# Sums of the queries' squares: one packed product for four units instead of a product after every unit

## The chip, the cores and the metric

The kernel runs on one core of a Trainium2 chip. The metric is device time in microseconds (us). Engines: PE (TensorE, matrix products; PEld is its loading of the stationary operand), DVE (VectorE), ACT (ScalarE), POOL (GpSimd) and SP (SyncE, which issues most of the DMAs).

## The reference, cut to what matters

One inference step of one layer for 256 prompt tokens and 32 sample tokens (8 sequences of 4 new tokens). Its middle part projects the normalized input and normalizes each query head over its 64 elements:

```python
h  = rms(x); z = h @ w_in                       # one projection for everything
qa = rope(rms_norm(qa.reshape(b, t, 8, 64), q_norm_a), pos)   # DSA queries, 8 heads
qb = rope(rms_norm(qb.reshape(b, t, 8, 64), q_norm_b), pos)   # MoBA queries, 8 heads
rms_norm(x, g) = x * rsqrt(mean(x*x, axis=-1) + EPS) * g
```

After it come an indexer (scores, and the 64 best keys of each query), two attentions (MoBA, which at these lengths is causal attention, and DSA, over the chosen keys), the gates, and a second SwiGLU.

## The kernel before, in words

All matrix products with weights are made of three passes in a reduced fp32 form (`whi*nhi`, `whi*nlo`, `wlo*nhi`, lines 1192 to 1194). A weight unit is 128 output columns by 8 blocks of 128 input rows: 24 products of 288 tokens. ACT splits each unit's high part (`whi`, L615), DVE its low part (`wlo`, L852), four units ahead of PE.

The projection is a loop over 32 slots `u`, written out on every engine in one fixed order. Slot `u` holds unit `u` on PE; between the units PE does the small products of the attention. DVE evicts the unit from PSUM (L1095 for queries, keys and values, L1097 for the gates) and then does what is due in that slot. Units 8 to 11 are the MoBA queries (`U_QB`), 12 to 15 the DSA queries (`U_QA`); a unit holds two heads.

The queries' mean squares go this way. ACT squares the evicted unit (L798) into one of two buffers `act_tmp`. PE, one slot later and behind the next unit, multiplies the squares (stationary, 128 tokens or 32) with a selector of 8 columns (moving), three products per unit (L1426); they accumulate in one PSUM bank for the four units of a kind, with tokens in rows and heads in columns. In `POWER_SLOT` (13 for MOBA, 17 for DSA) DVE adds EPS (`qms`, L1089) and POOL raises to the power -0.5 (`rq`, L595). DVE needs MoBA's `rq` first in slot 16, in `attend(8)`: it waits for it at line 998 and negates it in L999 (`rq_neg`), ahead of all else that it does in that slot. PE expands `rq` for the sample rows (L1433) in `EXPAND_SLOT` (17 and 21).

POOL also turns the queries (rotary). Three slots behind a unit it multiplies by the cosine (L576), waits for DVE's product with the sine (L1105, in the same slot), and adds it (L579). Behind the last unit of a kind it copies the sample queries (L567, two copies). Within a slot POOL does the rotation, then the copies, then the power. The halves that the rotation swaps are moved by SP's DMAs (L487).

From slot 11 on there are attention steps: 0 to 7 are the indexer's (PE logits L1320, ACT Relu L740, DVE sums L1031), 8 to 15 MoBA's, 16 to 23 DSA's (DVE logits with mask and maximum L1011, ACT exponential L744, DVE scaling L1046, PE transposition L1351). From slot 15 DVE also searches the best keys (L982, L986). Steps 8 and 9 stand in slot 16, 10 and 11 in slot 18, 12 and 13 in slot 20; each is transposed on PE one slot later.

Of the kernel before, what the change touches and what calls it, by code (L numbers as in the profile page):

```python
# [24 lines left out]
ALU = mybir.AluOpType  # L25
ACT = mybir.ActivationFunctionType
AX = mybir.AxisListType.X

P = 128
EPS = 1e-6  # L30
# [6 lines left out]
NS_TOK = N_SEQ * N_NEW  # L37
# [4 lines left out]
HD = 64  # L42
HEADS = 8
# [17 lines left out]
C_EXPT = C_EXP + 2 * P  # L61
C_HSEL = C_EXPT + 2 * NS_TOK
C_QSEL = C_HSEL + HEADS
C_ALL = C_QSEL + 2 * 4 * HEADS


IDX, MOBA, DSA = 0, 1, 2
# [2 lines left out]
def head_of(kind, block, half):  # L70

    return block + 4 * half if kind == MOBA else 2 * block + half


def shape_constants():

    c = np.zeros((P, C_ALL), np.float32)
    half = HD // 2
    inv = (np.float32(ROPE_THETA) ** (-np.arange(half, dtype=np.float32) / np.float32(half))).astype(np.float32)
    pos = np.concatenate([np.arange(NP_TOK), np.tile(PAST + np.arange(N_NEW), N_SEQ)]).astype(np.float32)  # L80
    ang = (pos[None, :] * inv[:, None]).astype(np.float32)
    c[:, C_COS:C_COS + N] = np.tile(np.cos(ang), (4, 1))
    c[:, C_SIN:C_SIN + N] = np.tile(np.concatenate([-np.sin(ang), np.sin(ang)]), (2, 1))
    p = np.arange(P)
    c[p, C_ID + p] = 1.0
    c[:, C_BLK:C_BLK + P] = (p[:, None] // HD == p[None, :] // HD) / HD
    c[:, C_ONE:C_ONE + P] = 1.0 / D
    keys = np.arange(2 * P)
    c[:, C_CAUSAL:C_CAUSAL + 2 * P] = np.where(keys[None, :] <= P + p[:, None], 0.0, NEG)
    b, t = np.arange(NS_TOK) // N_NEW, np.arange(NS_TOK) % N_NEW  # L90
    c[:NS_TOK, C_MASKS + PAST:C_MASKS + NK_S] = np.where(
        (b[:, None] == b[None, :]) & (t[None, :] <= t[:, None]), 0.0, NEG)
    rb, rh, rt = p // 32, p % 32 // N_NEW, p % N_NEW
    for g in range(2):
        e = (b[:, None] == 4 * g + rb[None, :]) & (t[:, None] == rt[None, :])
        c[:NS_TOK, C_EXP + g * P:C_EXP + (g + 1) * P] = e
        c[:, C_EXPT + g * NS_TOK:C_EXPT + (g + 1) * NS_TOK] = e.T
    c[:, C_HSEL:C_HSEL + HEADS] = rh[:, None] == np.arange(HEADS)[None, :]
    for kind in (MOBA, DSA):
        for m in range(4):  # L100
            for half in range(2):
                c[half * HD:(half + 1) * HD, C_QSEL + ((kind - 1) * 4 + m) * HEADS + head_of(kind, m, half)] = 1.0 / HD
    return c


# [95 lines left out]
TOK_SLOT, SCORE_SLOT = 10, 15  # L201
ROT_DELAY = 3
N_ROOTS = 2
POWER_SLOT, EXPAND_SLOT = {13: MOBA, 17: DSA}, {17: MOBA, 21: DSA}
HALF_HD = HD // 2
SEARCH_SLOT, SEARCH_STEPS = 15, 2

# [20 lines left out]
def build(nc, a, o):  # L228
# [3 lines left out]
    with ctx:  # L232
        sems = {}

        def sem(name):
            sems[name] = ctx.enter_context(nc.semaphore(name))
            return sems[name]
# [3 lines left out]
        def sb(name, shape, dt=F32, at=None):  # L241
            size = int(np.prod(shape[1:])) * (2 if dt == BF16 else 4)
            where = here[0] if at is None else at
            t = nc.alloc_sbuf_tensor_at(name, shape, dt, offset=where)
            if at is None:
                here[0] += -(-size // 32) * 32
            return t, where

        def new(name, shape, dt=F32):
# [18 lines left out]
        ahi, _ = sb("ahi", [P, 4, N], F32R, at=blk(4))  # L268
        alo, _ = sb("alo", [P, 4, N], F32R, at=blk(16))
        gates, _ = sb("gates", [P, 16, N], at=blk(20))  # L270
        kv, _ = sb("kv", [P, 5, N], at=blk(36))
        roots, _ = sb("roots", [P, N_ROOTS, N], at=blk(16))
        masksb, _ = sb("masksb", [NS_TOK, NK_S], BF16, at=blk(43))
# [79 lines left out]
        (tok_T, tok_ready, va2_ready, wi_ready, wexp_ps, wexp_ready) = [sem(s) for s in  # L353
            "tok_T tok_ready va2_ready wi_ready wexp_ps wexp_ready".split()]

        (qms_ready, rq_ready, rq_ps, rcol_ready, minus_half) = [sem(s) for s in
            "qms_ready rq_ready rq_ps rcol_ready minus_half".split()]

        keys_apart, keys_twice = sem("keys_apart"), sem("keys_twice")

# [41 lines left out]
        def index_among(u, those):  # L402
            return those.index(u)
# [202 lines left out]
        def _(act):  # L606
# [108 lines left out]
            def evict(m):  # L715

                n = m - 8
                act.wait_ge(probsT_done, n + 1)
                if n >= 2:
                    act.wait_ge(pv_done, n - 1)  # L720
                else:
                    act.wait_ge(score_ps, 2)
                if step_kind(m)[1] == 2:
                    nc.scalar.activation(probsT[:, n % 2, 0:256], ps[2 + n % 2][:, 0:256], ACT.Copy)
                    nc.scalar.activation(probsT[0:NS_TOK, n % 2, 256:384], ps[2 + n % 2][0:NS_TOK, 256:384],
                                         ACT.Copy).then_inc(probsT_ready, 1)
                else:
                    nc.scalar.activation(probsT[:, n % 2, :], ps[2 + n % 2][:, :], ACT.Copy).then_inc(probsT_ready, 1)
# [33 lines left out]
            for u in range(U_END):  # L762
                for m in STEPS_OF_SLOT.get(u, []):
                    if m >= 10:
                        evict(m - 2)
                for m in STEPS_OF_SLOT.get(u, []):
                    attend(m)
                if u == TOK_SLOT:
                    for t in range(3):
                        r = P if t < 2 else NS_TOK  # L770
                        act.wait_ge(tok_T, t + 1)
                        nc.scalar.activation(tok[0:r, t, :], ps[(2, 3, 0)[t]][0:r, 0:T_ALL], ACT.Copy).then_inc(tok_ready, 1)

                    act.wait_ge(z_final, index_among(U_KB, ROTATED) + 1)
                    act.wait_ge(keys_apart, 32)
                    for name, b, w in (("k_a", 0, HD), ("kidx", 1, HD), ("k_b", 2, P), ("v_b", 3, P), ("v_a", 4, HD)):
                        act.dma_start(o[name], kv[0:w, b, :]).then_inc(out_done, 16)
                split_hi(vp + u + AHEAD)
                for m in STEPS_OF_SLOT.get(u, []):
                    outputs_hi(m - 2)  # L780
                if u == 0:
                    preload(ACT.Sqrt)
                    root(1)
                if u - 1 in NORMED:
                    i = index_among(u - 1, NORMED)
                    act.wait_ge(zms_done, i + 1)
                    if i >= N_ROOTS:
                        act.wait_ge(z_final, index_among(NORMED[i - N_ROOTS], ROTATED) + 1)
                    nc.scalar.activation(roots[:, i % N_ROOTS, :], ps[5][:, 0:N], ACT.Sqrt, bias=eps_col[:, 0:1]).then_inc(zroot_ready, 1)
                    if i == len(NORMED) - 1:  # L790
                        preload(ACT.Exp)
                if u in SCALED:
                    i = index_among(u, SCALED)
                    z = zloc[u]
                    act.wait_ge(z_ready, u + 1)
                    if i >= 2:
                        act.wait_ge(zms_done, i - 1)
                    nc.scalar.activation(act_tmp[:, i % 2, 0, :], z, ACT.Square).then_inc(zsq_ready, 1)  # L798
                    act.wait_ge(zsq_ready, i + 1)
                    r = HD if u == U_KAI else P  # L800
                    nc.scalar.activation(z[0:r], z[0:r], ACT.Copy, scale=gains[0:r, GAIN_OF[u]:GAIN_OF[u] + 1]).then_inc(zg_ready, 1)
            evict(N_STEPS - 2)
            evict(N_STEPS - 1)
            preload(ACT.Sigmoid)
# [34 lines left out]
        def _(dve):  # L839
# [223 lines left out]
            for u in range(U_END):  # L1063
# [20 lines left out]

                if u in POWER_SLOT:
                    kind = POWER_SLOT[u]
                    dve.wait_ge(zms_done, len(NORMED) + 4 * kind)
                    for r, c0, c1 in ((P, 0, 2 * HEADS), (NS_TOK, 2 * HEADS, 3 * HEADS)):
                        ins = nc.vector.tensor_scalar(qms[0:r, kind - 1, c0:c1], ps[Q_BANK[kind]][0:r, c0:c1], EPS, None, ALU.add)  # L1089
                    ins.then_inc(qms_ready, 1)  # L1090
                dve.wait_ge(unit_done, vp + u + 1)
                bank = ps[z_bank(u)]
# [83 lines left out]
        def _(pe):  # L1176
# [222 lines left out]
            for u in range(U_END):  # L1399
# [14 lines left out]
                    two_units(vp, (ps[z_bank(0)], ps[z_bank(1)]), KB - 1, KB, between=1)  # L1414
                elif u > 1:
                    unit(vp + u, ps[z_bank(u)], normed)
                if u - 1 in SCALED[len(NORMED):]:
                    i = index_among(u - 1, SCALED)
                    k, j = divmod(i - len(NORMED), 4)
                    bank = ps[Q_BANK[k + 1]]  # L1420
                    pe.wait_ge(zsq_ready, i + 1)
                    if k == 0 and j == 0:
                        pe.wait_ge(zroot_ready, len(NORMED))
                    for t in (0, 2, 1):
                        r = P if t < 2 else NS_TOK
                        ins = nc.tensor.matmul(bank[0:r, t * HEADS:(t + 1) * HEADS], act_tmp[:, i % 2, 0, t * P:t * P + r],  # L1426
                                               c_(C_QSEL + (4 * k + j) * HEADS, HEADS), start=j == 0 and t == 0, stop=j == 3 and t == 1)
                    ins.then_inc(zms_done, 1)
                if u in EXPAND_SLOT:
                    k = EXPAND_SLOT[u] - 1  # L1430
                    pe.wait_ge(rq_ready, 2 * k + 2)
# [97 lines left out]
```

## Time and profile before

| | |
|---|---|
| runs | 636.57 us median of 3 (635.41 to 637.0) |
| profiled execution | 636.13 us, span 634.5 us, mean granted clock 1.000 |
| PE | 626.0 us busy (99%) |
| DVE | 415.3 us busy (65%) |
| ACT | 296.2 us busy (47%) |
| POOL | 136.8 us busy (22%) |
| projection and attention (slots 0 to 31) | about 220 to 370 us of the span |

Times in rows are microseconds from the start of the span. The row of a timeline has start, duration, engine, line, operation, what it writes and reads, and how many are merged. A product's end is modelled, so durations of neighbours on PE overlap; the distance of two starts is what a product takes of PE. An fp32 product that is not in the reduced form shows as two passes, and a transposition as one. Busy shares are averages over stages with different limits.

### The profile page before, as it was taken

What the parts mean: (1) busy time and instruction counts of PE and PEld (TensorE: products, weight loads), DVE (VectorE), ACT (ScalarE), POOL (GpSimd) and SP (SyncE); (2) the same over time, 40 slices, a digit from 0 to 9 for tenths busy, and PEclk for the clock granted to TensorE, in tenths of its full rate; (3) what the DMA queues carried; (4) which work ended last, traced back from release to release, by engine and by line L of the source; (5) the groups of instructions that cost most, each with busy time, mean ns of one, the idle gap of its engine ahead of it and who ended that gap; (6) DMA issues with size and microseconds to landing.
All of it is one profiled execution on the core that took longest, in us unless ns stands there. A gap on an engine that the chain in (4) does not pass through costs nothing.

```text
span 634.5 us, 13060 instructions
## 1 busy us (share of the span) xinstructions
PE 626.0 (99%) x4810; PEld 607.7 (96%) x4810; DVE 415.3 (65%) x747; ACT 296.2 (47%) x480; POOL 136.8 (22%) x195
## 2 busy tenths in 40 slices
PE   8999999999999999999999999999999999999998
PEld 5999999999999998888889899999999999999998
DVE  5765656566555478599999849877666656574441
ACT  6653434344434345554544657454434344443330
POOL 1577775000011116464300000360000000000000
DMA  8777766545545546643232425535455455556530
GB/s 327 261 224 222 223 219 220 171 152 160 187 149 177 185 153 188 219 138 99 97 129 73 133 68 166 171 130 174 158 167 165 159 171 156 168 157 196 171 106 20
DMA packets 34907, 104.79 MB, mean 165 GB/s; under 512 B 6064, under 2 KB 8752, under 8 KB 34864
## 3 DMA queue, kind: packets, MB, share of 16 engines
q1 hardware_dynamic: 30432, 97.98, 47.4%
q0 software_dynamic: 3616, 4.73, 2.6%
q10 hardware_dynamic: 816, 1.51, 0.7%
q8 instruction: 27, 0.44, 0.3%
q14 instruction: 16, 0.13, 0.1%
HBM read 100.21 MB, written 1.70 MB: 161 GB/s over the span
## 4 chain that ended last, share of the span: by engine, by line
PE 83%; DVE 7%; DMA 2%; ACT 2%; SPq 2%; issue 1%; POOL 1%; ACTq 0%; POOLq 0%
PE ps L1192 26%; PE ps L1194 26%; PE ps L1193 26%; DVE wlo L852 2%; SPq L487 1%; DMA x<-in_x 1%; DVE acc L1031 1%; DVE probs L1046 1%; PE ps L1320 1%; DVE acc L986 1%; PE ps L1382 1%; DVE probs L1011 1%; PE ps L1392 1%; DVE tmp L1105 1%; PE ps L1351 1%
## 5 line engine op out<-in xcount | busy, mean ns | idle before, releaser
L852 DVE TENSOR_TENSOR wlo<-raw,whi 128x1024 fp32r<-128x1024 f32 (+2 forms) x180 | 217.3, 1211 | 120.9 <-ACT whi L615 120.6
L1192 PE MATMUL ps<-nhi,whi 128*128 128x288 f32 (+1 forms) x944 | 283.3, 300 | 1.9 <-DVE nlo L879 0.8
L1193 PE MATMUL ps<-nlo,whi 128*128 128x288 f32 (+1 forms) x944 | 278.5, 295 | 0.0
L1194 PE MATMUL ps<-nhi,wlo 128*128 128x288 f32 (+1 forms) x944 | 277.6, 294 | 0.0
L615 ACT ACTIVATE whi<-raw 128x1024 fp32r<-128x1024 f32 (+2 forms) x180 | 181.2, 1029 | 123.3 <-PE ps L1194 110.2
L1192 PEld LDWEIGHTS ps<-nhi,whi 128*128 128x128 f32 (+1 forms) x944 | 176.6, 187 | 7.0 <-issue 3.0
L1194 PEld LDWEIGHTS ps<-nhi,wlo 128*128 128x128 f32 (+1 forms) x944 | 177.4, 188 | 0.0
L1193 PEld LDWEIGHTS ps<-nlo,whi 128*128 128x128 f32 (+1 forms) x944 | 176.9, 187 | 0.3
L1192 PE MATMUL ps<-hhi,whi 128*128 128x288 f32 x336 | 99.5, 296 | 0.0
L1193 PE MATMUL ps<-hlo,whi 128*128 128x288 f32 x336 | 99.1, 295 | 0.0
L1194 PE MATMUL ps<-hhi,wlo 128*128 128x288 f32 x336 | 98.8, 294 | 0.0
L684 ACT ACTIVATE act_tmp<-act_tmp 128x288 f32<-128x288 f32 (+1 forms) x44 | 19.6, 445 | 111.4 <-DVE act_tmp L914 111.4
L1194 PEld LDWEIGHTS ps<-hhi,wlo 128*128 128x128 f32 x336 | 63.3, 188 | 0.0
L1193 PEld LDWEIGHTS ps<-hlo,whi 128*128 128x128 f32 x336 | 63.1, 188 | 0.0
L1192 PEld LDWEIGHTS ps<-hhi,whi 128*128 128x128 f32 x336 | 63.0, 187 | 0.0
L914 DVE TENSOR_TENSOR act_tmp<-ps,rstd 128x288 f32<-128x288 f32 (+1 forms) x44 | 20.1, 456 | 49.7 <-PE ps L1194 49.7
L534 POOL TENSOR_TENSOR act_tmp<-x 128x288 f32<-128x288 f32 x8 | 6.2, 773 | 193.0 <-DVE x L1163 97.9
L692 ACT ACTIVATE hhi<-tmp 128x288 f32 (+2 forms) x44 | 19.6, 444 | 35.1 <-DVE tmp L924 35.1
L744 ACT ACTIVATE probs<-probs,nmax 128x256 f32<-128x256 f32 (+1 forms) x32 | 14.2, 444 | 17.6 <-DVE nmax L1011 17.6
L554 POOL DMA_DIRECT2D kt<-in_cache_kidx_a x32 | 16.8, 526 | 21.5 <-issue 20.1
L879 DVE SCALAR_TENSOR_TENSOR nlo<-x,gains,nhi 128x288 fp32r<-128x288 f32 (+1 forms) x24 | 16.7, 713 | 6.9 <-ACT nhi L651 6.9
L651 ACT ACTIVATE nhi<-x,gains 128x288 fp32r<-128x288 f32 (+1 forms) x24 | 12.2, 529 | 19.1 <-DVE x L954 15.6
(184 smaller groups left out, 673.1 us busy)
## 6 DMA issues: line engine op xcount, KB each, us to landing
raw<-in_weights SPq DMA_DIRECT2D x164, 512.0 KB, 3.5
raw<-in_weights SPq DMA_DIRECT2D x16, 384.0 KB, 3.3
raw<-in_weights SPq DMA_DIRECT2D x4, 256.0 KB, 6.1
kt<-in_cache_kidx_a POOLq DMA_DIRECT2D x32, 32.0 KB, 3.1
kt<-in_cache_k_b POOLq DMA_DIRECT2D x16, 64.0 KB, 3.3
kt<-in_cache_k_a POOLq DMA_DIRECT2D x32, 32.0 KB, 3.1
vb_pg<-in_cache_v_b POOLq DMA_DIRECT2D x16, 64.0 KB, 3.1
cst<-in_constants ACTq DMA_DIRECT2D x1, 948.0 KB, 7.7
```

The lines of the kernel that those rows point to most:

```text
L554: nc.gpsimd.dma_start(dst, a[name][bass.ds(page, 1), :, :].rearrange("o p d -> p o d"))\
L615: nc.scalar.activation(whi[:, v % NU, 0:nk, 0:w], raw[:, v % NR, 0:nk, 0:w], ACT.Copy)\
L651: nc.scalar.activation(nhi[:, at, :], x[:, at, :], ACT.Copy, scale=gains[:, g]).then_inc(n_hi, 1)
L684: nc.scalar.activation(act_tmp[0:w, p % 2, 0, :], act_tmp[0:w, p % 2, 0, :], ACT.Silu).then_inc(silu_done, 1)
L692: nc.scalar.activation(hhi[0:w, at, :], tmp[0:w, p % 2, :, :], ACT.Copy).then_inc(h_hi, 1)
L744: ins = nc.scalar.activation(probs[:, m % 2, h * w:(h + 1) * w], ps[m % 2][:, 0:w] if form == 2 else probs[:, m % 2, h * w:(h + 1) * w], A ...
L852: nc.vector.tensor_tensor(wlo[:, v % NU, 0:nk, 0:w], raw[:, v % NR, 0:nk, 0:w], whi[:, v % NU, 0:nk, 0:w].bitcast(F32), ALU.subtract).then ...
L879: nc.vector.scalar_tensor_tensor(nlo[:, at, :], x[:, at, :], gains[:, g], nhi[:, at, :].bitcast(F32), ALU.mult, ALU.subtract).then_inc(n_l ...
L914: nc.vector.tensor_tensor(act_tmp[0:w, p % 2, 0, :], bank[0:w, 0:N], rstd[0:w, :], ALU.mult).then_inc(gate_scaled, 1)
L1192: nc.tensor.matmul(out[0:w, 0:N], h, hi, start=start and i == 0, stop=False)
L1193: nc.tensor.matmul(out[0:w, 0:N], h, lo, start=False, stop=False)
L1194: ins = nc.tensor.matmul(out[0:w, 0:N], l, hi, start=False, stop=stop and done is not False and i == len(ks) - 1)
```

## The change

The squares of four units are kept (`q_sq`, two kinds by four units, in memory that the gates use later). When the fourth is there, four products with the same stationary selector (128x32, two columns of which are not zero) and the squares as the moving operand write to four groups of 32 rows of one bank, side by side, each 288 columns. ACT copies the bank to `q_sums`, and one slot later PE transposes it in three pieces, so that tokens stand in rows again. DVE's addition of EPS reads two of every 32 columns. `POWER_SLOT` becomes 14 and 18; `EXPAND_SLOT` stays. ACT no longer waits for the sums before it squares the next unit.

```diff
-C_ALL = C_QSEL + 2 * 4 * HEADS
+C_ALL = C_QSEL + 32
...
-POWER_SLOT, EXPAND_SLOT = {13: MOBA, 17: DSA}, {17: MOBA, 21: DSA}
+POWER_SLOT, EXPAND_SLOT = {14: MOBA, 18: DSA}, {17: MOBA, 21: DSA}
+QSUM_SLOT = {U_QB + 4: MOBA, U_QA + 4: DSA}
...
+        q_sq, _ = sb("q_sq", [P, 2, 4, N], at=blk(28))
+        q_sums, _ = sb("q_sums", [P, 2, N], at=blk(26))
...
                     act.wait_ge(z_ready, u + 1)
-                    if i >= 2:
-                        act.wait_ge(zms_done, i - 1)
-                    nc.scalar.activation(act_tmp[:, i % 2, 0, :], z, ACT.Square).then_inc(zsq_ready, 1)
+                    square_at = act_tmp[:, i, 0, :] if u in NORMED else q_sq[:, (i - len(NORMED)) // 4, (i - len(NORMED)) % 4, :]
+                    nc.scalar.activation(square_at, z, ACT.Square).then_inc(zsq_ready, 1)
...
+                if u in QSUM_SLOT:
+                    kind = QSUM_SLOT[u]
+                    act.wait_ge(qsum_done, kind)
+                    nc.scalar.activation(q_sums[:, kind - 1, :], ps[Q_BANK[kind]][:, 0:N], ACT.Copy).then_inc(qsum_ready, 1)
...
                 if u in POWER_SLOT:
                     kind = POWER_SLOT[u]
-                    dve.wait_ge(zms_done, len(NORMED) + 4 * kind)
-                    for r, c0, c1 in ((P, 0, 2 * HEADS), (NS_TOK, 2 * HEADS, 3 * HEADS)):
-                        ins = nc.vector.tensor_scalar(qms[0:r, kind - 1, c0:c1], ps[Q_BANK[kind]][0:r, c0:c1], EPS, None, ALU.add)
+                    dve.wait_ge(qms_T, kind)
+                    order = "p (t s j) -> p t j s" if kind == MOBA else "p (t j s) -> p t j s"
+                    for r, t0, t1 in ((P, 0, 2), (NS_TOK, 2, 3)):
+                        dst = qms[0:r, kind - 1, t0 * HEADS:t1 * HEADS].rearrange(order, t=t1 - t0, j=4, s=2)
+                        src = ps[Q_BANK[kind]][0:r, t0 * P:t1 * P].rearrange("p (t j c) -> p t j c", t=t1 - t0, j=4)[:, :, :, 0:2]
+                        ins = nc.vector.tensor_scalar(dst, src, EPS, None, ALU.add)
                     ins.then_inc(qms_ready, 1)
...
-                if u - 1 in SCALED[len(NORMED):]:
-                    i = index_among(u - 1, SCALED)
-                    k, j = divmod(i - len(NORMED), 4)
-                    bank = ps[Q_BANK[k + 1]]
-                    pe.wait_ge(zsq_ready, i + 1)
-                    if k == 0 and j == 0:
-                        pe.wait_ge(zroot_ready, len(NORMED))
-                    for t in (0, 2, 1):
+                if u in QSUM_SLOT:
+                    kind = QSUM_SLOT[u]
+                    pe.wait_ge(zsq_ready, len(NORMED) + 4 * kind)
+                    pe.wait_ge(zroot_ready, len(NORMED))
+                    for j in range(4):
+                        ins = nc.tensor.matmul(ps[Q_BANK[kind]][32 * j:32 * j + 32, 0:N], c_(C_QSEL, 32),
+                                               q_sq[:, kind - 1, j, :], start=True, stop=True)
+                    ins.then_inc(qsum_done, 1)
+                if u - 1 in QSUM_SLOT:
+                    kind = QSUM_SLOT[u - 1]
+                    pe.wait_ge(qsum_ready, kind)
+                    for t in range(3):
                         r = P if t < 2 else NS_TOK
-                        ins = nc.tensor.matmul(bank[0:r, t * HEADS:(t + 1) * HEADS], act_tmp[:, i % 2, 0, t * P:t * P + r],
-                                               c_(C_QSEL + (4 * k + j) * HEADS, HEADS), start=j == 0 and t == 0, stop=j == 3 and t == 1)
-                    ins.then_inc(zms_done, 1)
+                        ins = nc.tensor.transpose(ps[Q_BANK[kind]][0:r, t * P:(t + 1) * P], q_sums[:, kind - 1, t * P:t * P + r], ident)
+                    ins.then_inc(qms_T, 1)
```

## Rows read from the trace of the kernel before

**Rows 1.** Waits of PE, 262 to 319 us: waiter, releaser, total, times, longest.
```profile
PE ps L1351 <- DVE probs L1046: 1.1, 3, 0.6
PE ps L1320 <- ACT probs L740: 0.7, 1, 0.7
```

**Rows 2.** Waits of PE, 317.1 us to the end.
```profile
PE ps L1351 <- DVE probs L1046: 0.2, 1, 0.2
```

**Rows 3.** Waits of DVE, 270.4 to 317.4 us.
```profile
DVE wlo L852 <- ACT whi L615: 0.3, 1, 0.3
```

**Rows 4.** Chain that ended last, in order of time: start, duration, what.
```profile
263.69 1.07 ACT probs L740 x2
...
269.42 1.07 ACT whi L615
270.51 1.67 DVE wlo L852
...
287.57 0.71 DVE rq_neg L999
...
317.07 0.66 PE ps L1351 x4
```

**Rows 5.** Timeline of PE in slot 16: the products that go.
```profile
290.14 0.76 PE L1426 MATMUL ps<-cst,act_tmp 128*128 128x8 f32 x6
290.76 0.38 PE L1192 MATMUL ps<-nhi,whi 128*128 128x288 f32 x1
```

**Rows 6.** Timeline of PE, three stretches: one product alone, four side by side, transpositions.
```profile
238.10 0.65 PE L1442 MATMUL ps<-act_tmp,cst 128*128 128x288 f32 x2
...
317.88 0.64 PE L1310 MATMUL ps<-kt,qz 128*32 128x256 f32 x8
...
327.52 0.38 PE L1347 MATMUL ps<-cst,probs 128*128 128x128 f32 x2
```

**Rows 7.** Line L1105: count, then min/median/max in ns.
```profile
L1105 DVE TENSOR_TENSOR tmp<-tmp,cst x14: 440/456/1068, 236.3 to 307.5; 128x288 f32<-128x288 f32 x14
```

**Rows 8.** Timeline of DVE, slots 14, 16 and 18.
```profile
282.47 1.06 DVE L1105 TENSOR_TENSOR tmp<-tmp,cst 128x288 f32<-128x288 f32 x1
...
287.50 0.77 DVE L999 TENSOR_SCALAR rq_neg<-rq 128x16 f32<-128x16 f32 x1
...
292.57 0.62 DVE L1046 TENSOR_SCALAR probs<-probs,rinv 128x256 f32<-128x256 f32 x2
...
303.79 1.03 DVE L1046 TENSOR_SCALAR probs<-probs,rinv 128x256 f32<-128x256 f32 x2
...
304.93 1.18 DVE L1046 TENSOR_SCALAR probs<-probs,rinv 128x256 f32<-128x256 f32 x2
```

**Rows 9.** Timeline of POOL: rotations, copies and powers.
```profile
259.16 0.64 POOL L567 COPY qz<-qi 64x128 f32<-64x128 f32 x2
...
278.42 5.63 POOL L595 TENSOR_TENSOR rq<-qms,eps_col 128x16 f32<-128x16 f32 x2
284.02 0.79 POOL L576 TENSOR_TENSOR qb<-qb,cst 128x288 f32<-128x288 f32 x1
284.89 0.79 POOL L579 TENSOR_TENSOR qb<-qb,tmp 128x288 f32<-128x288 f32 x1
285.75 1.52 POOL L567 COPY qz<-qb 64x128 f32<-64x128 f32 x2
287.34 0.90 POOL L576 TENSOR_TENSOR qa<-qa,cst 128x288 f32<-128x288 f32 x1
...
300.67 4.50 POOL L595 TENSOR_TENSOR rq<-qms,eps_col 128x16 f32<-128x16 f32 x2
```

**Rows 10.** Chain, 262 to 300 us: two of the index sums of slot 13.
```profile
277.80 0.81 DVE acc L1031
278.64 0.36 DVE acc L1031
```

**Rows 11.** Stretch 290 to 318 us: busy time by engine, clock, DMA.
```profile
290.00:318.00 28.00, 26.93 (x222) 23.98 (x224) 27.09 (x96) 15.16 (x41) 9.41 (x10) 1.00 0.31 102
```

More of the change, by code:

```diff
@@ L98, in shape_constants @@
     c[:, C_HSEL:C_HSEL + HEADS] = rh[:, None] == np.arange(HEADS)[None, :]
[L99 to L102, printed above, removed]
+    for half in range(2):
+        c[half * HD:(half + 1) * HD, C_QSEL + half] = 1.0 / HD
     return c
@@ L354, in build @@
             "tok_T tok_ready va2_ready wi_ready wexp_ps wexp_ready".split()]
-        (qms_ready, rq_ready, rq_ps, rcol_ready, minus_half) = [sem(s) for s in
-            "qms_ready rq_ready rq_ps rcol_ready minus_half".split()]
+        (qsum_done, qsum_ready, qms_T, qms_ready, rq_ready, rq_ps, rcol_ready, minus_half) = [sem(s) for s in
+            "qsum_done qsum_ready qms_T qms_ready rq_ready rq_ps rcol_ready minus_half".split()]
         keys_apart, keys_twice = sem("keys_apart"), sem("keys_twice")
```

## The prediction

> **What bounds the kernel now.** The page calls PE busy nearly throughout, so the change, which takes products off PE, looks like a gain of its own size. I read the waits by stage before I believe that. First PE's waits in the stretch that is touched: two places, 0.7 us on ACT's Relu and 1.1 us, in three pieces, on DVE's scaled probabilities [rows 1]. After 317.1 us PE waits for nothing but 0.2 us [rows 2]: from there on the end moves with the start of that stretch, one to one. Then DVE's waits from 270.4 to 317.4 us: 0.3 us in all [rows 3]. DVE is the fuller engine there, and the chain agrees: from DVE's split at 270.51 it runs on DVE, past `rq_neg` at 287.57, until PE's transposition at 317.07 can begin [rows 4]. It comes to 270.51 from PE's unit 12, over ACT's split at 269.42; and unit 12 stands behind a logits product that waited for ACT's Relu of 263.69 [rows 1, 4]. So between 264 and 317 us what counts is when DVE gets through, and PE saves into a wait.
>
> **PE: what goes and what comes.** A block of three products (six passes) takes 0.62 us from its start to the next unit's (290.14 to 290.76) [rows 5]; eight blocks are 5.0 us. Instead, for each kind, eight passes of 288 columns in four row groups and three transpositions. Eight such passes of 256 columns last 0.64 us where they stand side by side already, about what two passes of one 288-column product take alone (0.65) [rows 6]. Scaled to 288 columns: 0.72; one after the other they would be at most 4 x 0.65 = 2.6. I take 0.72, since the pattern of the row is the same (128x32 stationary, four groups of one bank). Transpositions: two last 0.38 [rows 6], so three are at most 0.57. Per kind 1.3, for two 2.6: PE saves 2.4 us by these bounds.
>
> Where it saves: three of MoBA's four blocks go in slots 9 to 11 (1.9 us), ahead of the logits that wait for the Relu at 263.69. ACT gets there by its own order (output DMAs, a split, a square), not by PE, so PE's 0.7 us of wait grows and slot 12 starts when it did. In slot 12 the packed products take the place of a block. From slot 13 to 16 PE gets 1.2 us ahead (two blocks less is 1.24; 0.57 for 0.62 in slot 13; 0.72 for 0.62 in slot 16) and gives 0.57 of it back in slot 17. This lengthens its 1.1 us of wait on L1046. Worth on the path: 0; with the cover gone, that is with DVE ahead, 0.6, and 2.4 if the Relu of 263.69 came earlier too.
>
> **ACT and DVE.** ACT gets two copies of 288 columns from PSUM; two of 512 take 1.07 [rows 4], so at most 0.53 each. They stand in slots 12 and 16; DVE's users of ACT's later work in those slots come more than that later, so 0 (bare: 0.5 each, 1.1 together). DVE's addition of EPS keeps its two instructions and moves a slot. Read in pairs from every 32 columns its price may differ, but it is 16 columns wide: 0. Its new wait is for the transpositions right behind unit 13 on PE, while DVE has the eviction, the split and the index sums of slot 13 to do first: 0; what is queued behind it on DVE would be all of slot 14. The constants shrink by 32 columns, a load at the start: 0.
>
> **POOL: the step that decides.** The power of MoBA moves from slot 13 to 14. On POOL that is more than a slot: it passes the rotation of unit 11 (L576, L579) and the two copies of sample queries. L579 needs DVE's L1105 of slot 14. So the power now starts behind a DVE instruction that stands close ahead of DVE's own use of the power in slot 16, L999.
>
> Before: L1105 starts at 282.47, L999 at 287.50 [rows 8], 5.03 us apart, and the power had been done by then (278.42 + 5.63 = 284.05) [rows 9]. After, counted from the start of L1105: its own 0.46, the median [rows 7]; L579 0.79; copies 0.64 to 1.52; the pair of powers 4.50 to 5.63 [rows 9]; three handovers, 0.07 each as from 284.89 + 0.79 to 285.75 [rows 9], 0.2. Sum 6.6 to 8.6. L999 comes 1.6 to 3.6 us later against L1105, and with it everything of slot 16 on DVE. I take the low end, 1.6: the long copies and the long pair ran beside DVE's two-operand work, and now DVE stands idle for the second half of the pair.
>
> Two collisions change. An index sum beside a POOL rotation takes 0.81, the one behind it 0.36 [rows 10]. L576 of unit 11, held back behind the power at 284.02 until now [rows 9], would run right behind L579 of unit 10, beside the sums of slot 13: +0.45 on L1105 (0 if it misses them). L1105 itself, 1.06 beside the power, is 0.46 in the sum already. L999's 0.77 beside L576 of 287.34 [rows 8, 9] stays: the same L576 again follows the power.
>
> The DSA power moves from slot 17 to 18, behind the last rotation and its copies, to about 310 us, so it leaves two pairs of L1046 that now take 1.03 and 1.18 instead of 0.62 [rows 8]: -0.4 and -0.6, together -0.9 rounded down (0 if it meets others instead). Its user, PE's L1433 in slot 21, has probabilities to wait for behind it that come at 317.
>
> On the contention, the trace shows nothing against the first power, of 128x16: the sum at 278.64 ran in 0.36 us beside it [rows 9, 10]. The Trainium skill (SBUF — State Buffer, "Who interferes with whom") says that a VectorE instruction with two SBUF inputs and a GpSimd instruction that reads SBUF exclude each other, the later one blocked until the first finishes. For rotations the trace agrees (0.81 against 0.36); for that power it doesn't. By the page the split of slot 15 would wait for that power too, but inside the stall, with some 0.5 us left over.
>
> Sum on DVE: +1.6 + 0.45 - 0.9 = +1.1 us, all of it on the path until 317. The profiled execution took 636.13, so 637.2; the median of the runs is 0.44 higher: **637.7 us** on their scale. Bounds of the same terms: 1.6 + 0 - 0.9 = +0.7 to 3.6 + 0.45 - 0 = +4.0.
>
> **Rivals.**
> A, slower: the stall has its full size. The pair takes 5.63 and the copies 1.52 as they did in the MoBA rows, and the DSA power meets DVE's work of slots 19 and 20 instead: +4.0, 640.6 us. For it: both long rows are of this very kind and stage. Against: the 4.50 of the second pair, and DVE's own standstill. It decides when the power ends over 7 us behind the start of L1105 of slot 14.
> B, faster: PE's saving comes through, 636.57 - 2.4 = 634.2 us. For it: PE's share, and PE's waits are small. Against: DVE's 0.3 us of wait in 47 us [rows 3]. It would need the power in time, DVE ahead and an earlier Relu; without the last it is 0.6, no difference that is measured.
> C, the change doesn't do what it says: the four products run one after the other, 2.6 instead of 0.72 per kind, or 1.9 more. In slot 16 the stall hides it. In slot 12 it delays unit 13 by 1.9, of which DVE's work of slot 12 covers the larger part: I put down +0.7 more, 638.4 us, between 637.7 (all hidden) and 639.6 (none).
> D, the clock: PE's waits around slot 17 grow from 1.1 us by what it is ahead (1.2) and by the stall (1.6 to 3.6). The trace has a granted clock of 1.00, the 2.4 GHz level, in a stretch with 28.00 - 26.93 = 1.07 us without PE [rows 11]. If PE fell to 1.2 GHz for one unit, 24 of products that average 0.12 us (26.93 / 222), it would lose 2.9 us: 640.6. The Trainium skill (TensorE: Matmul & The Clock Gate, "Why this matters for your kernels") warns of idle gaps between bursts for this reason; no row here shows such a fall.
>
> **How the numbers follow.** What a measurement of this kernel can tell from no change is about 0.3%, 1.9 us: 634.7 to 638.5. Forecast 0.60, with 636.5 to 638.7 as its own range (0.53 within 0.3%, 0.07 slower). A 0.22 (0.18 slower, 0.04 within). B 0.08 (0.07 faster, 0.01 within). C 0.06 (0.05 within, 0.01 slower). D 0.04 (0.03 slower, 0.01 within). Faster 0.07, within 0.64, slower 0.29. The range for 8 in 10 goes from 635.2, which leaves out most of B, to 640.2, which takes in A until its last part.
>
> **What would show it.** Right: DVE idle for 1.5 to 3.5 us ahead of L999 in slot 16, ended by POOL's power; the power at about 285 us; L1105 of slot 14 near 0.46; L1046 of slot 18 near 0.62 a pair; PE's wait on L1046 and on the new copy grown to over 3 us together; no waits of PE after that. The eight new passes in about 0.7 us. Wrong: no wait ahead of L999 (then POOL's order has more slack than I give it, and the gain of slot 18 stands alone); PE's starts after 317 earlier than before; a granted clock under 1; new waits behind ACT's copies or behind L1433 of slot 21.

## The result and the profile after

The changed kernel takes 637.70 us, the median of 20 runs (636.23 to 639.63); the kernel before takes 635.59 us in 20 runs beside it (634.84 to 638.32). The ratio is 1.0032, 95% interval [1.0024, 1.0041]: slower by 2.1 us, at the edge of what can be told from no change. The prediction started from 636.57, a median of three runs; against 635.59 its sum of +1.1 us would have been 636.7. So its 637.7 agrees partly by the luck of that base, and 1.0 us of the difference stands in no term of the sum. Two executions of the experiments, one of 860.31 us (filler in slots 9 to 11) and one of 1008.24 us (the kernel before with DSA's power moved), ran in a slower state at mean granted clocks of 0.655 and 0.558 and are in no median or ratio below.

The profiled execution took 637.78 us with a span of 636.1 (before: 636.13 and 634.5). The stall of the forecast is there. Waits of DVE after the change, 271.4 to 319 us (waiter, releaser, total, times, longest), where before had 0.3 us in all [rows 3]:

```profile
DVE rq_neg L1003 <- POOL rq L596: 2.5, 1, 2.5
```

Line numbers have moved: L999 is now L1003, L595 is L596, L576 and L579 are L577 and L580, L1105 is L1112, L1031 is L1035, L1046 is L1050, L1351 is L1358. The chain that ended last (start, duration, what) shows how POOL comes to stand on it, for the line of DVE alone in [rows 4]:

```profile
256.24 3.04 DMA kv<-kv
259.41 1.14 PE ps L1327 x8
...
278.16 0.81 DVE acc L1035
278.99 0.79 DVE acc L1035
279.80 0.36 DVE acc L1035
...
283.47 0.38 DVE tmp L1112
283.98 0.81 POOL qb L580
285.56 2.17 POOL rq L596
...
288.47 1.64 POOL rq L596
290.13 0.78 DVE rq_neg L1003
...
318.72 0.66 PE ps L1358 x4
```

The timeline of POOL, 268 to 318 us, is the order that the prediction wrote down (start, duration of the group, in brackets the idle time before it and its releaser):

```profile
278.76 0.86 POOL L577 TENSOR_TENSOR qb<-qb,cst 128x288 f32<-128x288 f32 x1
283.98 0.80 POOL L580 TENSOR_TENSOR qb<-qb,tmp 128x288 f32<-128x288 f32 x1 [4.36 <-DVE tmp L1112]
284.85 0.63 POOL L568 COPY qz<-qb 64x128 f32<-64x128 f32 x2
285.56 4.54 POOL L596 TENSOR_TENSOR rq<-qms,eps_col 128x16 f32<-128x16 f32 x2
290.07 0.80 POOL L577 TENSOR_TENSOR qa<-qa,cst 128x288 f32<-128x288 f32 x1
```

And the timeline of DVE has what answers to [rows 8]:

```profile
283.40 0.44 DVE L1112 TENSOR_TENSOR tmp<-tmp,cst 128x288 f32<-128x288 f32 x1
...
290.13 0.77 DVE L1003 TENSOR_SCALAR rq_neg<-rq 128x16 f32<-128x16 f32 x1 [2.46 <-POOL rq L596]
...
306.27 0.62 DVE L1050 TENSOR_SCALAR probs<-probs,rinv 128x256 f32<-128x256 f32 x2
...
307.00 0.62 DVE L1050 TENSOR_SCALAR probs<-probs,rinv 128x256 f32<-128x256 f32 x2
```

The second view to read is PE's, and it shows what the sum left out. Waits of PE, 240 to 319 us:

```profile
PE ps L1437 <- ACT q_sums L805: 2.2, 1, 2.2
PE ps L1327 <- DMA kv<-kv: 1.7, 1, 1.7
...
PE ps L1358 <- DVE probs L1050: 0.3, 1, 0.3
```

The wait for keys by DMA, in slot 11, is new. Behind it the granted clock halves. Busy time by stretch (length; PE, PEld, DVE, ACT, POOL busy with counts; granted clock; DMA share; GB/s) of the kernel after:

```profile
256.00:260.70 4.70, 2.65 (x19) 2.02 (x18) 1.19 (x2) 1.04 (x4) 4.29 (x7) 1.00 0.82 284
260.70:264.10 3.40, 3.40 (x16) 3.40 (x16) 0.66 (x1) 1.72 (x3) 1.22 (x3) 0.51 0.63 183
```

and of the kernel before, same stretches:

```profile
256.00:260.70 4.70, 4.70 (x37) 4.24 (x36) 0.46 (x1) 0.19 (x1) 3.90 (x8) 1.00 0.78 245
260.70:264.10 3.40, 3.40 (x27) 3.22 (x25) 1.19 (x2) 2.25 (x4) 0.81 (x1) 1.00 0.45 138
```

Busy PE is 3.40 us in both of the later rows, so the busy share hides it; the count (16 products for 27) and the clock (0.51, the 1.2 GHz level) show it. What PE did ahead of it: 2.65 us of work in 4.70.

One more thing can be read from all the profiles of this study. The span, less the start of PE's first product on samples behind the search (L1310 in [rows 6], L1317 after), is 634.5 - 317.88 = 316.6 before and 636.1 - 319.54 = 316.6 after, and 316.6 to within 0.1 in the profiles of the eight experiments too. All that differs between these kernels happens ahead of that product.

### The profile page after: what moved, and what is told of

Same layout as the page of the kernel before. It is cut to its first block, busy times and chain, and to the rows that moved or that the text cites. A ratio compares the mean times of both kernels' runs of the same rounds, so it can differ in the third digit from the quotient of the medians.

```text
span 636.1 us, 13002 instructions
## 1 busy us (share of the span) xinstructions
PE 624.3 (98%) x4784; PEld 604.8 (95%) x4784; DVE 413.5 (65%) x747; ACT 296.4 (47%) x482; POOL 134.5 (21%) x195
## 4 chain that ended last, share of the span: by engine, by line
PE 83%; DVE 7%; DMA 3%; POOL 2%; SPq 2%; ACT 2%; issue 1%; POOLq 0%; ACTq 0%
PE ps L1199 27%; PE ps L1201 26%; PE ps L1200 26%; DVE wlo L856 1%; DVE acc L1035 1%; SPq L488 1%; DMA x<-in_x 1%; PE ps L1327 1%; PE ps L1389 1%; DVE probs L1050 1%; DVE probs L1015 1%; PE ps L1399 1%; POOL rq L596 1%; DVE acc L990 1%; PE ps L1358 1%
```

## The experiments

Each was timed in five rounds beside the kernel before (median 635.64 us beside the first four, 635.71 beside the others). The theory when they began: about half of the 2.1 us is the moved power's stall, half is the clock. The rival: the power is all of it, or PE's saving hides under something.

**The powers in their old slots, the rest of the change kept.**

```diff
-POWER_SLOT, EXPAND_SLOT = {14: MOBA, 18: DSA}, {17: MOBA, 21: DSA}
+POWER_SLOT, EXPAND_SLOT = {13: MOBA, 17: DSA}, {17: MOBA, 21: DSA}
```

> The changed kernel with the powers back in slots 13 and 17; the packed products stay. Theory (stall and clock): two things cost the 2 us, VectorE's 2.5 us wait for POOL's power ahead of L1003 (of which 0.9 comes back in slot 18 and 0.6 through L1112), about +1.0 net, and a fall of PE's clock to half after PE's longer wait in slot 11, about +1.0. Here the first goes and the second stays: 0.3 to 1.2 us over the kernel before, no wait of VectorE ahead of L1003, a granted clock of 0.997 or less in the profile. Rival 1 (all clock): about 2 us over, as the changed kernel. Rival 2 (all stall): no difference from the kernel before. Rival 3 (the packed products cost PE more than they save): 1 us or more over, with PE later at every slot after 12 at full clock.

Measured: 635.77, ratio 1.0002 [0.9991, 1.0012]. This is below the 0.3 to 1.2 us over the kernel before that the theory gave; in number it is the rival that lays all on the stall. DVE's 2.5 us wait is gone. In the profiled execution PE still waits in slot 11, and its clock still falls (4 of the 11 runs have a fall, table below):

```profile
254.00:259.40 5.40, 3.16 (x24) 2.83 (x22) 2.73 (x4) 2.06 (x6) 5.11 (x6) 1.00 0.91 296
259.40:262.80 3.40, 3.35 (x13) 2.62 (x14) 0.00 (x0) 0.28 (x1) 2.12 (x6) 0.50 0.74 229
```

So the packing alone, with 2.4 us less for PE to do by the prediction's bounds, is worth nothing measurable in the median; the order of the powers is worth 637.70 - 635.77 = 1.9 us, falls of the clock that come with it included.

**The kernel before with the powers moved as the change moves them.**

```diff
-POWER_SLOT, EXPAND_SLOT = {13: MOBA, 17: DSA}, {17: MOBA, 21: DSA}
+POWER_SLOT, EXPAND_SLOT = {14: MOBA, 18: DSA}, {17: MOBA, 21: DSA}
```

> The kernel before, with the powers in slots 14 and 18 and nothing else. Theory (stall and clock): the stall alone, about +1.0 us over the kernel before (VectorE waits some 2.5 us ahead of L999, a pair of L1046 in slot 18 takes 0.62 instead of 1.03), granted clock 1.00 around 260 us. Rival 1 (all clock): 0. Rival 2 (all stall): +2.0. Rival 3 (the packed products): 0.

Measured: 637.05, 1.0018 [1.0009, 1.0028], +1.4 us, between the theory's +1.0 and the +2.0 of the rival that lays all on the stall. Its profile, at a clock of 1.00, has the stall in full with no packed product in the kernel:

```profile
DVE rq_neg L999 <- POOL rq L595: 2.5, 1, 2.5
```

**The kernel before with the DSA power alone moved.**

```diff
-POWER_SLOT, EXPAND_SLOT = {13: MOBA, 17: DSA}, {17: MOBA, 21: DSA}
+POWER_SLOT, EXPAND_SLOT = {13: MOBA, 18: DSA}, {17: MOBA, 21: DSA}
```

> The kernel before, with only the DSA power moved from slot 17 to 18. Theory: the relief of slot 18 alone, two pairs of L1046 at 0.62 instead of 1.03 and 1.18 us, and VectorE sets the pace there, so 0.9 us faster than the kernel before (634.7), clock 1.00. Rival (PE or another sets the pace in slots 18 to 21): 0.

Measured: 634.87 in 11 runs, 0.9987 [0.9978, 0.9996]: -0.8 us, faster than before. The two moves can now be priced apart: DSA's -0.8, MoBA's 637.05 - 634.87 = +2.2. The sum had -0.9 and 1.6 + 0.45 = +2.05.

**The work of the old blocks put back on PE in slots 9 to 11, as filler whose results nothing uses** (beside the change's own products, which stay).

```diff
+                if U_QB <= u - 1 < U_QB + 3:
+                    j = u - 1 - U_QB
...
+                    for t in (0, 2, 1):
+                        r = P if t < 2 else NS_TOK
+                        nc.tensor.matmul(ps[5][0:r, 400 + t * HEADS:400 + (t + 1) * HEADS], q_sq[:, 0, j, t * P:t * P + r],
+                                         c_(C_QSEL, HEADS), start=True, stop=True)
```

> The changed kernel, with the old blocks of three products kept in slots 9 to 11 as filler; their sums go to columns of the bank that nothing reads. PE gets 1.9 us of work back in front of the wait in slot 11 and 12. Theory (stall and clock): the clock stays at 1.00, the stall stays: about +1.0 us over the kernel before, so 1 us faster than the changed kernel although PE does more. Rival 1 (all clock): no difference from the kernel before. Rival 2 (all stall): +2.0, as the changed kernel. Rival 3 (the packed products): +2.0 or more.

Measured: 637.49 in 8 runs, 1.0030 [1.0019, 1.0040]. A miss: no faster than the changed kernel. In the profiled execution the filler holds the clock in slot 11, and it falls in slot 17 instead. Stretches of this kernel:

```profile
256.00:260.70 4.70, 4.67 (x37) 4.22 (x36) 0.46 (x1) 0.23 (x2) 3.93 (x8) 1.00 0.80 247
...
290.00:295.80 5.80, 3.58 (x27) 3.11 (x26) 5.56 (x23) 4.38 (x11) 1.48 (x2) 1.00 0.10 25
295.80:299.20 3.40, 3.40 (x16) 2.44 (x14) 3.30 (x9) 1.20 (x2) 1.54 (x2) 0.50 0.33 106
```

PE's products in slot 17 say what came ahead of it, a wait of 2.2 us for ACT's copy of the sums (in brackets), and what the half clock does to the groups behind it (1.86 and 2.00 us; the same two groups take 1.09 and 1.13 in the profile of the kernel after, where the same wait of 2.2 us was followed by a granted clock of 1.00: the fall comes in some executions only):

```profile
294.58 0.55 PE L1446 MATMUL ps<-cst,q_sums 128*128 128x128 f32 x3 [2.22 <-ACT q_sums L805]
295.06 0.61 PE L1452 MATMUL ps<-rq,cst 32*128 32x8 f32 x4
295.59 1.86 PE L1358 MATMUL ps<-cst,probs 128*128 128x128 f32 x8
297.38 2.00 PE L1327 MATMUL ps<-kv,qb 64*128 64x256 f32 x8
```

The copy itself is short; on ACT it stands behind the exponentials and a split, which stand behind DVE's stall. ACT's timeline in the kernel after:

```profile
291.95 0.51 ACT L745 ACTIVATE probs<-probs,nmax 128x256 f32<-128x256 f32 x1 [4.73 <-DVE nmax L1015]
...
294.24 1.04 ACT L616 ACTIVATE whi<-raw 128x1024 fp32r<-128x1024 f32 x1
295.18 0.39 ACT L805 ACTIVATE q_sums<-ps 128x288 f32<-128x288 f32 x1
```

**Filler in both places**: the same, and ten products ahead of the wait in slot 17.

```diff
+                    if kind == DSA:
+                        for j in range(10):
+                            nc.tensor.matmul(ps[5][:, 400:512], ident, q_sq[:, 1, j % 4, 0:112], start=True, stop=True)
                     pe.wait_ge(qsum_ready, kind)
```

> The changed kernel, with the old blocks as filler in slots 9 to 11 and with ten products (about 2 us) that nothing reads in slot 17, ahead of PE's wait for the copied sums. Theory (stall and clock): the changed kernel's 2 us are the stall, about 1.3 as the late power alone cost, and falls of PE's clock behind two waits, in slot 11 and in slot 17; with filler in both places the clock stays at 1.00 in nearly all runs, VectorE still waits 2.5 us for the power, and the time is 636.9, below the changed kernel's 637.7. Rival (the clock costs nothing, the packed products and their copies do): 637.6 or more, as with the first filler alone.

Measured: 636.40, 1.0011 [1.0002, 1.0020]. All 11 runs had a granted clock of 1.00, and DVE's wait of 2.5 us stayed. PE does 3 x 0.62 + 2.4 = 4.2 us more than in the kernel after (a block as in [rows 5], and 2.38 us for the ten products), and the kernel is 1.3 us faster in the median. Stretches of its profile:

```profile
256.00:260.70 4.70, 3.82 (x31) 3.47 (x30) 0.72 (x2) 0.58 (x3) 4.23 (x8) 1.00 0.76 255
...
295.80:299.20 3.40, 3.40 (x27) 2.45 (x25) 3.33 (x10) 2.21 (x4) 0.25 (x1) 1.00 0.02 5
```

The profiled execution is the slowest of the 11, 638.18 us, although its granted clock is 1.00. In its chain the keys of slot 11 land at 259.60, later than in any other of the profiles:

```profile
255.76 3.84 DMA kv<-kv
```

PE waits 0.9 us for it there. So late keys can come without a fall of the clock, and the spread of the runs is not the clock alone.

**The kernel before with work taken off PE and nothing else moved.** The first three units of each kind get one product of a block's three; the sums lack the others.

```diff
-                    for t in (0, 2, 1):
+                    for t in ((0, 2, 1) if j == 3 else (0,)):
```

> The kernel before, with one product of three in the blocks of the first three units of each kind: the sums of half the prompt's tokens and of the samples lack those units, and PE does some 2.5 us less in slots 9 to 15. Powers and all else as before. Theory (VectorE and the Relu of slot 12 set the pace): no gain, 635.6 at full clock, and a clock fall around 260 us in some runs, so 635.6 to 636.4 in the median. Rival (PE's saving comes through): 633.1.

Measured: 635.53, 0.9996 [0.9987, 1.0005]. PE's waits, 240 to 319 us:

```profile
PE ps L1320 <- issue: 1.5, 1, 1.5
PE ps L1320 <- ACT probs L740: 1.2, 1, 1.2
PE ps L1351 <- DVE probs L1046: 1.1, 3, 0.6
PE ps L1446 <- ACT tok L772: 0.8, 1, 0.8
```

Most of the 2.5 us taken off PE came back as waits: 4.6 us in these places, which had 0.7 and 1.1 before [rows 1] ("issue" is a wait for which the profile shows no releaser), while a wait of 0.8 us on DVE's eviction fell to 0.2. The clock fell in 4 of the 11 runs, though not in the profiled one.

**The changed kernel with MoBA's power back in slot 13 and DSA's left in slot 18.**

```diff
-POWER_SLOT, EXPAND_SLOT = {14: MOBA, 18: DSA}, {17: MOBA, 21: DSA}
+POWER_SLOT, EXPAND_SLOT = {13: MOBA, 18: DSA}, {17: MOBA, 21: DSA}
```

> The changed kernel with MoBA's power back in slot 13 and DSA's left in 18. Theory: no stall, the relief of slot 18 stays, and a fall of the clock around 260 us in about a third of the runs: 634.9 at full clock as the kernel before with the same slots, 635.9 with a fall, median 634.9 to 635.3. Rival (the 0.7 us of PE that the packed products save from slot 13 on come through): 634.2 at full clock.

Measured: 634.78, 0.9985 [0.9976, 0.9994]: 2.9 us faster than the kernel after, 0.9 faster than before. Of the runs, 7 of 11 had a fall, not a third; the four at full clock have a median of 634.26, the rival's 634.2 and not the theory's 634.9. POOL's order there, to be held against that of the kernel after above:

```profile
278.91 5.64 POOL L596 TENSOR_TENSOR rq<-qms,eps_col 128x16 f32<-128x16 f32 x2
284.52 0.78 POOL L577 TENSOR_TENSOR qb<-qb,cst 128x288 f32<-128x288 f32 x1
285.38 0.80 POOL L580 TENSOR_TENSOR qb<-qb,tmp 128x288 f32<-128x288 f32 x1
```

The power ends at 284.55, 3.4 us ahead of its user (L1003 at 288.00), though the pair takes 1.1 us longer.

**The same with the filler of slots 9 to 11.**

> As the one before, with the old blocks as filler in slots 9 to 11. Theory: no stall, no fall: clock 1.00 and 634.9, as the kernel before with powers in 13 and 18, though PE does about 0.7 us less from slot 13 on. Rival (that saving comes through): 634.2. Rival (packed products cost more): 635.6.

Measured: 635.04, 0.9987 [0.9978, 0.9996]. The filler lowers the number of runs with a fall from 7 to 2 of 11 and puts PE's work back; against 634.78 without it the median does not gain. At full clock the median is 634.93, the theory's 634.9.

The mean granted clock of every run tells how long the clock was down in it. Medians in us (number of runs); a stretch at half clock like that of 260.70 to 264.10 above takes 0.5 x 3.40 / 636 = 0.003 off the mean, so 0.997 is read as one fall, 0.994 to 0.995 as two, 0.992 as three. One more run of the kernel with filler in slots 9 to 11 had 0.949 and 637.14 us, which this reading does not explain.

```
                                 1.00 or 0.999   0.997        0.994-0.995   0.992
before (beside the experiments)  635.66 (64)     636.54 (2)
after                            636.56 (3)      636.86 (7)   638.33 (8)    639.47 (2)
powers in old slots              635.32 (7)      636.35 (3)   637.67 (1)
before, powers moved             636.92 (10)     637.41 (1)
before, DSA's power moved        634.87 (11)
filler in slots 9 to 11          637.24 (2)      637.35 (3)   637.98 (2)
filler in both places            636.40 (11)
before, less work on PE          635.31 (7)      636.10 (3)   637.32 (1)
after, MoBA's power back         634.26 (4)      635.12 (7)
the same, with filler            634.93 (9)      635.77 (2)
```

## Why the prediction came out as it did

**The stall was right, in mechanism and in size.** From the start of L1112 to L1003 it is 290.13 - 283.40 = 6.73 us, against 5.03 before [rows 8]: +1.7, where the sum had +1.6. The low end that I took was the right one: pair 4.54 (4.50 taken), copies 0.63 (0.64), L1112 0.44 (0.46). The reason given, that the long rows were long because they ran beside DVE's work, holds: with the power back in slot 13 the pair takes 5.64 again and the copies behind it 1.52.

**The collision was right.** Two index sums beside rotations, 0.81 and 0.79, and then 0.36, against one before [rows 10]: +0.43 for +0.45. **Slot 18 was right:** the pairs take 0.62 and 0.62 instead of 1.03 and 1.18 [rows 8], -1.0 for -0.9. In the runs the two moves together cost +1.4 us in the kernel before (1.3 among runs at full clock), and the changed kernel with its clock held costs +0.7; the sum said +1.1.

**PE's part was right in its price.** Eight packed passes run side by side, and cost even less than 0.72; timeline of PE after, slots 12 and 13:

```profile
269.85 0.69 PE L1429 MATMUL ps<-q_sq,cst 128*32 128x288 f32 x8
270.47 0.72 PE L1327 MATMUL ps<-kv,qi 64*128 64x128 f32 x8
...
274.86 0.49 PE L1437 MATMUL ps<-cst,q_sums 128*128 128x128 f32 x3
275.28 0.64 PE L1317 MATMUL ps<-kt,qz 128*32 128x256 f32 x8
```

Start to next start is 0.62 and 0.42 us. Rival C (one after the other) is out. So is rival B: the packing alone gave +0.1 us (-0.6 to +0.8 by its interval), not -2.4, and thinning the old blocks gave nothing either. A smaller part may come through: at full clock alone the kernels with less work on PE are 0.3 to 0.6 us below their counterparts (635.32 and 635.31 against 635.66, 636.56 against 636.92, 634.26 against 634.87). But these are 3 to 7 runs of each such kernel, picked out by their clock, so it is not shown.

**The step that failed is "PE saves into a wait ... Worth on the path: 0", together with the 0.04 for rival D.** The prediction let the saved 1.9 us of slots 9 to 11 fall into the wait for the Relu of 263.69. PE met another wait first: the keys of slot 11, whose transfer ended at 259.28 (256.24 + 3.04 in the chain). Before, it ended at 258.57, with PE busy until its logits at 258.90; from the chain before:

```profile
255.38 3.19 DMA kv<-kv
```

The wait is 1.7 us: PE is there sooner, and the transfer was 0.7 late. Unit 11 then ran at half clock and took 4.92 us (260.47 to 265.39) instead of 3.3 (259.96 to 263.27), and slot 12's unit began at 266.45 instead of 265.87. That delay is not the clock's alone. ACT's output DMAs wait for the same keys, and the Relu behind them began 0.53 later (264.22 for 263.69 [rows 4]); ACT's timeline after:

```profile
264.22 1.06 ACT L741 ACTIVATE probs<-ps 128x512 f32<-128x512 f32 x2
```

Before, slot 12's unit began 265.87 - 263.69 = 2.18 us behind the start of the Relu. The same distance from 264.22 is 266.40, so by this estimate the late Relu alone would have held it nearly as long as the half clock did. DVE's split of 270.51 [rows 4] came at 271.47, 0.96 later. Of this some 0.5 goes with the late keys; the rest is what the fall can have added in this execution, an estimate, since no profile has this fall with the keys on time. 0.46 us was won back because the split took 1.21 us instead of 1.67. So the profiled execution adds up: +0.96 - 0.46 + 0.43 puts L1112 of slot 14 later by 0.93 (283.40 for 282.47), the stall adds 1.70, slot 18 takes off 0.98, and the transposition of 317.07 [rows 4] stands at 318.72, +1.65, as the whole execution does (637.78 - 636.13).

Rival D's place (slot 17) and its cause (PE's waits grow by what PE is ahead and by the stall) were named rightly, and it does happen there (shown with the filler of slots 9 to 11). Its price was too high and its chance much too low. The fall in slot 11 cost PE 1.6 us (4.92 for 3.3), not 2.9. Between the runs with none and with one, the whole kernel lost 0.3 us after the change, 0.1 with the filler of slots 9 to 11 and 0.8 to 1.0 in the four other changed or thinned kernels: the waits behind a fall cover a part. Of the signs written down for being wrong, a granted clock under 1 did come; and PE's waits on L1046 and the new copy reached 2.5 us (0.3 + 2.2), not the 3 written down for being right. But 17 of 20 runs have one or more, and the median of all is 1.1 us above that of the three runs without. Where the second and third fall of a run lie, or whether they are one longer one, was not seen, as only one execution per kernel is profiled; slots 11 and 17 are the two places that the profiles show. Nor is it settled why the keys came late: in the three profiles with a fall in slot 11 the second transfer of keys was issued at 256.1 to 256.2, in the seven others (before among them) at 254.9 to 255.8. This goes with a fall that comes in some runs and not in others, but nothing was run on it.

**What is shown and what is not.** Shown: the order of the powers alone makes the stall and +1.4 us; the packing alone makes nothing that is measured; the clock falls with work taken off PE and nothing else moved (4 of 11 runs, against 2 of 66), and filler in both places holds it up in all 11 runs and takes 1.3 us off the changed kernel. The two parts alone come to 1.4 + 0.1 = 1.5 us of the 2.1. That the rest is the falls which appear only with both is read from the clocks above; the 0.6 is about what such a comparison can resolve, and how much of it is late keys instead stays open.

The Trainium skill (TensorE: Matmul & The Clock Gate, "Why this matters for your kernels") warns against idle gaps between bursts of products. The runs agree in the sign: in the profiles the clock fell behind waits of 1.3 us (MoBA's power back) to 2.2 us (filler in slots 9 to 11). Not every such wait brings it: the 2.2 us of slot 17 in the profile after did not.

## What to carry to other kernels

Before work is taken off an engine that looks full, find what it waits for in that stage: where another engine or a transfer sets the pace, the saved time becomes a wait, and on PE a wait can cost its clock as well. When a step is moved by one slot, write down everything that it is moved past on its queue, and from whom those wait. The best order here was the cheapest edit: leave the step with a close user where it was, and move only the one whose user has time. That move needs no packing: it gives 634.87 us in the kernel before and 634.78 in the changed one.

## What the runs showed that was not expected

More work on PE can make the kernel faster: 4.2 us of useless products took the changed kernel from 637.70 to 636.40 us.

POOL's two powers treat DVE differently. Line L596, a large power (128x16) and a small one (32x8) for each kind of query, in the kernel with MoBA's power back (count; min/median/max in ns), and then in the kernel after:

```profile
L596 POOL TENSOR_TENSOR rq<-qms,eps_col x4: 1623/2796/2986, 278.9 to 312.2; 128x16 f32<-128x16 f32 x2, 32x8 f32<-32x8 f32 x2
```

```profile
L596 POOL TENSOR_TENSOR rq<-qms,eps_col x4: 1623/2270/2931, 285.6 to 314.3; 128x16 f32<-128x16 f32 x2, 32x8 f32<-32x8 f32 x2
```

The large power (2.93 to 2.99 us) did not hold up DVE's split of two SBUF inputs at 286.09, which took 1.22 us as elsewhere. The small one took 1.63 us with DVE idle and, with MoBA's power back, 2.68 us behind the same kind of split, and L1112 beside it took 1.07 us instead of 0.44. The Trainium skill (SBUF — State Buffer, "Who interferes with whom") has such pairs exclude each other for a whole instruction: the small power and the rotations agree, the large power does not, and the measurement decides.
